# Matmuls of constants into empty PSUM banks in the planned pauses of TensorE

## The diff under test

In the planner, when a step of TensorE begins more than 0.6 us after the one before it ended (by the plan), a step `warm` is put ahead of it, if some bank is empty by the plan. It holds as many matmuls of 512 columns as fill half of the pause at 0.213 us each, at most 24. They multiply two constants (an identity and a mask) into the empty bank that has been empty for longest; nothing reads the result, and the bank counts as empty still. The warm step waits for that bank's last reader and for nothing else. One more is planned ahead of the fence.

```diff
+WARM = 0.5
...
+    def keep_warm(now, last=()):
+
+        n = min(round(WARM * (now - free["P"]) / 0.213), 24)
+        idle = [(max((e.end for e in held.get(b, ())), default=0.0), b) for b in range(8)
+                if b not in last and all(e.end is not None and e.end <= now for e in held.get(b, ()))]
+        if now - free["P"] > 0.6 and n and idle:
+            b = min(idle)[1]
+            st = ("warm", len(plan.warm))
+            plan.warm.append((b, plan.fills[b], n))
+            plan.order["P"].append(st)
...
-            best.start, best.end, free[e] = now, now + us + TAIL[e], now + us
+            best.start, best.end = now, now + us + TAIL[e]
+            if e == "P":
+                keep_warm(now)
+            free[e] = now + us
...
+    keep_warm(max(free.values()))
     plan.steps = sorted(begun, key=lambda st: (begun[st] is None, begun[st]))
     plan.add("fence")
...
-            if k == "fence":
+            if k == "warm":
+                b, u, m = plan.warm[st[1]]
+                pe.wait_ge(s("done%d" % b), u)
+                for _ in range(m):
+                    pe.matmul(pb[b][:, 0:PT], lhsT=ident_b[:], rhs=segmask[:], start=True, stop=True)
+            elif k == "fence":
                 pe.drain().then_inc(s("fence"), 1)
```

More of the change, by code:

```diff
@@ L55, in __init__ @@
         self.count = {}
+        self.warm = []
     def fix(self, key, b):
@@ L896, in program_pe @@
             k = st[0]
-            p = st[1] if len(st) > 1 and k not in ("mz", "my", "ot", "fo", "st") else 0
+            p = st[1] if len(st) > 1 and k not in ("mz", "my", "ot", "fo", "st", "warm") else 0
             full = FULL[p]
```

## What the kernel has to compute

```python
h = rmsnorm(x, norm_g)
z = h @ w_in                              # 2048 -> 10368 columns
# RWKV-7: token shift, low-rank decay and iclr, then per token
#   S = S * d + (S a) b^T + v k^T ;  y = S r          (16 heads of 64)
y_r = (groupnorm(y) + bonus) * silu(z_rg) @ w_out_rwkv
# RG-LRU: causal conv of 4, block-diagonal gates, h_t = a_t h_{t-1} + b_t
y_g = (hseq * silu(z_lg)) @ w_out_lru
merged = sigmoid(m_r) * y_r + sigmoid(m_g) * y_g
out = rmsnorm(x + merged @ w_out)         # and the new shift, wkv, conv and lru states
```

## Baseline

| | |
|---|---|
| median of 3 runs | 2062.75 us (2062.74 to 2168.37) |
| the profiled execution: its own time, its span | 2068.86 us, 2067.7 us |
| spans of the 8 cores in it | 2046.5 to 2067.7 us |
| mean granted TensorE clock of the slowest core | 0.923 |
| TensorE busy | 1732.4 us (84%), 22959 matmuls |
| VectorE, ScalarE, GpSimd busy | 59%, 51%, 8% |
| chain that ended last: TensorE, VectorE, issue, ScalarE | 53%, 19%, 14%, 10% |
| longest wait in total: the 64x64 matmuls of line 1039 for VectorE's cast of line 1653 | 58.3 us, 35 times, at most 3.8 us |
| next: the first transposes (line 913) for ScalarE (line 1226) | 57.8 us, 2 times, at most 38.5 us |

### One profiled run, no edit

One profiled execution on the slowest core, in us unless ns is written; L12 is line 12 of the kernel. 1 busy time (PEld: TensorE's weight loads), 2 busy tenths in 40 slices (PEclk: granted clock), 3 DMA queues, 4 the chain that ended last, 5 costly groups with the idle time before them and its releaser, 6 DMA issues.

```text
span 2067.7 us, 60813 instructions; the slowest of 8 cores (2046.5 to 2067.7 us)
## 1 busy us (share of the span) xinstructions
PE 1732.4 (84%) x22959; PEld 937.5 (45%) x22959; DVE 1217.3 (59%) x2516; ACT 1056.5 (51%) x1979; POOL 167.4 (8%) x213
## 2 busy tenths in 40 slices
PE   2588889688788898888888788887776999999998
PEld 1244545454445454444444444444443444444443
DVE  2265877587667679687776868595753122222233
ACT  3567777877775676565646465755541111110122
POOL 1000000000000002010110101010211111110000
PEclk9688899899899999999998989998867999999999
DMA  9113210311022021304031312222214656554342
GB/s 204 61 33 89 58 23 13 96 33 23 13 53 33 13 43 22 64 13 73 12 63 23 52 33 43 43 39 36 37 29 76 96 98 97 95 84 69 99 162 105
DMA packets 65860, 121.49 MB, mean 59 GB/s; under 512 B 39973, under 2 KB 40206, under 8 KB 62302
## 3 DMA queue, kind: packets, MB, share of 16 engines
q0 software_dynamic: 24512, 72.91, 21.9%
q1 hardware_dynamic: 41070, 44.70, 7.2%
HBM read 177.10 MB, written 13.47 MB: 92 GB/s over the span
## 4 chain that ended last, share of the span: by engine, by line
PE 53%; DVE 19%; issue 14%; ACT 10%; DMA 2%; DVEq 1%; ACTq 0%; POOL 0%; SPq 0%; POOLq 0%
PE pb L950 11%; PE pb L1155 11%; PE pb L1188 6%; PE pb L1166 5%; PE pb L887 4%; DVE s_ARENA L1653 2%; PE pb L1033 2%; DMA s_ARENA<-xprev 2%; DVE s_ARENA L1763 2%; PE pb L1013 1%; PE pb L880 1%; PE pb L1039 1%; DVE s_ARENA L1791 1%; PE pb L1052 1%; ACT s_ARENA L1218 1%
## 5 line engine op out<-in xcount | busy, mean ns | idle before, releaser
L950 PE MATMUL pb<-s_hTB,s_WB 128*128 128x512 bf16 x1536 | 394.7, 391 | 2.1 <-ACT s_ARENA L1386 1.8
L1155 PE MATMUL pb<-s_hTB,s_WB 128*128 128x512 bf16 x1024 | 227.8, 381 | 5.7 <-DVEq L1504 5.7
L1819 DVE TENSOR_TENSOR s_ARENA<-pb,s_ARENA 128x512 f32<-128x512 f32 (+1 forms) x96 | 48.3, 517 | 274.9 <-PE pb L1166 274.9
L950 PE MATMUL pb<-s_HA,s_WB 128*128 128x512 bf16 x768 | 209.7, 403 | 0.1
L950 PEld LDWEIGHTS pb<-s_hTB,s_WB 128*128 128x128 bf16 x1536 | 131.1, 99 | 147.0 <-issue 25.8
L1441 ACT ACTIVATE s_ARENA<-pb 128x512 f32<-128x512 f32 (+1 forms) x96 | 40.6, 457 | 304.1 <-PE pb L1155 304.1
L686 POOL DMA_DIRECT2D s_WB<-w_in x106 | 57.2, 540 | 1351.1 <-PE pb L880 746.2
L1155 PEld LDWEIGHTS pb<-s_hTB,s_WB 128*128 128x128 bf16 x1024 | 99.1, 98 | 120.8 <-issue 7.9
L1316 ACT CAST s_ARENA<-pb 128x512 bf16<-128x512 f32 x192 | 110.2, 579 | 84.3 <-PE pb L1034 83.9
L1653 DVE CAST s_ARENA<-pb 128x512 bf16<-128x512 f32 x160 | 109.8, 686 | 72.8 <-PE pb L1052 72.2
L1033 PE MATMUL pb<-s_ARENA 64*64 64x128 bf16 x1536 | 108.1, 236 | 51.9 <-DVE s_ARENA L1653 29.9
(11 more groups left out here) (257 smaller groups left out, 3572.5 us busy)
## 6 DMA issues: line engine op xcount, KB each, us to landing
s_WB<-w_in POOLq DMA_DIRECT2D x106, 512.0 KB, 5.4
s_ARENA<-xprev SPq DMA_DIRECT2D x8, 1024.0 KB, 11.6
s_ARENA<-xown SPq DMA_DIRECT2D x8, 1024.0 KB, 5.5
s_hTB<-xown SPq DMA_DIRECT2D x8, 1024.0 KB, 5.7
yp<-s_hTB SPq DMA_DIRECT2D x16, 512.0 KB, 2.6
s_ARENA<-wout POOLq DMA_DIRECT2D x11, 512.0 KB, 6.1
s_ARENA<-swkv SPq DMA_DIRECT2D x8, 512.0 KB, 4.8
o_wkvs<-s_ARENA SPq DMA_DIRECT2D x8, 512.0 KB, 4.0
```

Of the source, the lines that this page charges most:

```text
L950: i = pe.matmul(ps(key)[:, 0:PT], lhsT=wt[:, kc, :], rhs=HT[p // 2][:, kc, cols(p)], start=(kc == 0), stop=(kc == 15))
L1155: i = pe.matmul(ps(st, h)[:, 0:PT], lhsT=wt[:, kc, :], rhs=hTB[:, kc, cols(h)], start=(kc == 0), stop=(kc == 15))
```

## Forecast, written ahead of the run

The prediction took TensorE, with the short waits between it, VectorE and ScalarE, to bound the kernel. From 2063 us it took off 38 for the clock and added 20 for delayed work: 2045 us, range 2000 to 2090.

## Measured

Run time went down by 1.2%.

| | before | changed |
|---|---|---|
| median | 2065.43 us (4 runs) | 2040.87 us (4 runs) |
| ratio to before | | 0.9883, 95% interval 0.9857 to 0.9908 |
| the profiled execution: its own time, its span | 2068.86, 2067.7 us | 2041.01, 2039.8 us |
| clock, median of the cores of die 0, die 1 | 0.928, 0.927 | 0.969, 0.971 |

A forecast was written before the change was run, and what follows sets the result against it.

The forecast's parts named there:

- What binds: Staged part: TensorE with short waits between it, VectorE and ScalarE, busy 35 to 42 of 51.7 us; dense end gains nothing.
- The gain by the clock: Staged part: half of the clock falls prevented, 45 us of matmul time, of which 38 us on the path.
- the 240 us at the lower clock in the staged part: Estimated part of 318 us at the lower level that lies in the staged part, holding 180 us of work.
- The step that set the last units aside: Start and last units: the rest of the low-clock time, where TensorE has little to do anyway.
- The added work: Planned pauses: 350 added matmuls, 80 us of TensorE, most falling into real pauses.
- What the added work costs: Where the run does not have the planned pause, added matmuls delay real work: about 20 us on the path.
- The way to the other side: Half of 80 us lands ahead of ready work, falls come all the same: 2100 us; slower by over 2%: 0.16.

## Afterwards

### Why the prediction came out right in time, and which of its steps did not

The main cause is that the bursts keep TensorE's clock at 2.4 GHz through pauses in which it used to fall to 1.2 GHz. Over the eight cores the time at the lower clock went from 299.7 to 97.6 us and the real matmuls took 65.4 us less; the kernel took 24 us less (2065.43 to 2040.87 us, ratio 0.9883, interval 0.9857 to 0.9908). That it is their work is shown: with each burst cut down to a single matmul of 16 columns, the waits and places kept, the clock was back at 0.929 and 0.925 and the kernel took 2071.3 us, ratio 1.0026. That their work acts through the clock was not tested apart from it; it is read from the matmul time: in every kernel with full-sized bursts the real matmuls became shorter by 0.39 to 0.45 us for each us of them that no longer ran at the lower level.

- **What binds.** That the staged part is where time is lost, and the dense part gains nothing, was right, though 35 to 42 us of TensorE in a 51.7 us slice are its thinner slices; most had 41 to 47. Cut at the same instructions, the stretches with the lowest clock gained most (13.7 us of 179 at the end of the staged part, where the clock had been 0.76), and behind it the lead stayed the same. The Trainium skill, "TensorE: Matmul & The Clock Gate", section "HAM oscillation — how this bites in real kernels", describes a kernel whose TensorE is throttled again in each wait and starts the next work at the slow level. This trace agrees, with waits for VectorE and ScalarE: 49 falls before and 21 after, and on core 3 before, each but the last, at the end of TensorE's work, has at least 2.7 us of real matmuls at 0.50.
- **The gain by the clock.** It was put at half of the falls and 45 us of matmul time, 38 us of them on the path. Measured were 57% fewer falls, two thirds less low time (97.6 of 299.7 us left) and 65.4 us of matmul time. The share of busy time in the low stretches was put at three quarters, and 0.74 was measured. The mechanism was right and the size too small: the 240 us at the lower clock in the staged part were about 292. The step that set the last units aside, because TensorE "has little to do anyway" there, failed: on core 3 it was busy for 126.7 of the last 178.6 us of the staged part, 56.8 of them at the lower clock, and 13.7 of the 35.8 us of gain came there.
- **The added work.** This term was mis-sized: 350 matmuls and 80 us were forecast, the planner put in 603 and they added 141.6 us to TensorE's busy time.
- **What the added work costs.** The step "where the run does not have the planned pause, they delay real work: about 20 us on the path" failed as a mechanism. That most bursts fall into real pauses was right (406 of 603 matmuls), and a third, 197, did stand ahead of ready work. Built alone they made the kernel faster, not slower (2059.0 us, ratio 0.9960, 0.9941 to 0.9979); leaving them out of the change did not make it faster (ratio 0.9911, 0.9887 to 0.9934, in the place of 0.9883); and doubled they added 2.5 us for 43.6 us of work. What they push back comes mostly out of pauses: those shrank by 38.1 us and real work by 15.7 us when 43.8 us of these bursts were added to the kernel before, and by 26.8 and 11.5 us when another 43.6 us were added to the changed one. The trace shows why: on core 3, 32 of these 49 bursts stood ahead of four matmuls or fewer, some 1 us, behind which the kernel before paused for 59.3 us in all; with the bursts ahead of them 25.9 us of these pauses were left. A burst that is a short step too early is still paid out of the pause. What one costs where no pause follows soon stays open.
- **The way to the other side** was a kernel of 2100 us, half of 80 us ahead of ready work and the falls as before. The first half happened, at nearly the size named (43.8 us), and did not make the kernel slower; the second did not happen.

So the 2045 us came close to 2040.87 us in part by luck: the gain (45 us of matmul time forecast, 65.4 measured) and the added work (80 us forecast, 141.6 measured) were both too small, and they pull the time in opposite directions.

Why 65 us of saved matmul time gave only 24 us is settled in part. Filling the whole planned pause saved 18.7 us more of matmul time and added 112.7 us of bursts, and the kernel's ratio was 0.9938 (0.9921 to 0.9954) in the place of 0.9883 (0.9857 to 0.9908), 11 us longer: past some amount the bursts do cost. An estimate by least squares over the first five kernels of this table is 0.86 us gained per us of saved matmul time and 0.23 us lost per us of added burst; the last two were built after it (all in us, gains by the ratios, of 2065.43):

| bursts | matmul time saved | added by bursts | gain measured | gain by the fit |
|---|---|---|---|---|
| the change | 65.4 | 141.6 | 24.2 | 23.7 |
| each cut to 16 columns | -4.6 | 9.4 | -5.4 | -6.2 |
| the whole planned pause | 84.1 | 254.3 | 12.8 | 13.7 |
| only the 90 in real pauses | 49.1 | 100.9 | 18.4 | 19.0 |
| only the 49 ahead of ready work | 15.7 | 43.8 | 8.3 | 3.4 |
| the change with those 49 doubled | 75.0 | 184.6 | 19.8 | 22.0 |
| the change, again | 63.5 | 141.1 | 22.3 | 22.2 |

By this fit the prediction's prices were near, 38 of 45 us for the gain (0.84) and 20 of 80 us for the bursts (0.25). What it had wrong is where the cost lies: the bursts in real pauses carry it too (49.1 us saved and 18.4 us gained), and those ahead of ready work carry less than their share. The fit is not a mechanism: no kernel had the higher clock without the bursts, so the two terms were never measured apart, and why the bursts in pauses cost anything stays open.

### What to carry to other kernels

Where TensorE waits often and briefly, read the granted clock beside its busy time: work that runs behind a fall takes longer (512-column matmuls 427 ns apart in the place of 216), and filler in the pauses can buy part of it back, here 65 us of matmul time for 142 us of filler and 1.2% of the time. The filler need not hit the pauses exactly: most of what missed them here stood about 1 us ahead of one, and that pause absorbed the delay. Its amount matters: half of the planned pause was better than all of it. Test filler by shrinking its work with its waits kept; that separates its work from its waits and places in one run.

### What the runs showed that was not expected

The granted clock of the kernel before is overstated at its start. The page shows 1.00 for the first 38 us, in which TensorE did nothing, and its first clock record on core 3 comes only 44.5 us in. The first 44 transposes, before (timeline: start, duration, line, count):

```profile
38.50 4.99 PE L913 MATMUL pb<-s_ident_b,s_ARENA 128*128 128x128 bf16 x44 [38.50 <-ACT s_ARENA L1226]
```

and in the changed kernel, where a burst of 24 matmuls at 6.45 us had brought a record early, with the windows around them:

```profile
38.71 4.99 PE L936 MATMUL pb<-s_ident_b,s_ARENA 128*128 128x128 bf16 x44 [25.40 <-ACT s_ARENA L1249]
...
13.40:38.70 25.30, 0.00 (x0) 0.02 (x1) 0.00 (x0) 13.69 (x16) 0.00 (x0) 0.56 1.25 223
38.70:43.70 5.00, 4.99 (x44) 3.95 (x44) 3.94 (x9) 0.00 (x0) 0.00 (x0) 0.50 1.09 249
```

Both took 4.99 us, one recorded at 0.50, so the other ran at 1.2 GHz as well. The Trainium skill, "TensorE: Matmul & The Clock Gate", section "What's actually happening", has the throttled state as the default that activity releases; the equal durations agree with it. The mean of 0.923 on core 3 before is then nearer to 0.912 (44.5 of 2067.7 us counted at half in the place of whole), and a comparison of mean clocks understates the change. The early burst itself bought nothing: the clock was down again before the first real matmul.

In the dense part, with the matmuls of all eight cores running at once, the clock records show 1.00 on every core until the last 8 us, before and after the change, and in the changed kernel the 512-column matmuls start 216 ns apart on each of them (median); no level but 0.50 and 1.00 stands in them.
